# A decoder step's sample search moved from VectorE to ScalarE, and the first loads and some stores of its mixers moved

## What was changed

The samples' search counts by a sum of signs on ScalarE, in three steps for each halving, as the odd prompt tiles already do; its interval is kept with the sign turned. Buffers of the mixers' first loads are opened ahead of both blocks; from the first block's tiles 12 to 14 on, the constants, tile 0's rows and product and the first four weight pieces are loaded into them, and the sample tile's product store is no longer waited for at the end of that block but by its first readers. The even tiles' product is evicted into the mixers' buffer prb. In the first block ScalarE starts on a small Square instead of on a wait for constants, the first 512 columns of a tile go ahead of the next tile's turn, and GpSimd's copies of key pages begin two tiles later. The store of mixer B's gated rows moves from place 42 to 70 for tiles 0 to 5, and the samples' mask stores move.

```diff
+N_AHEAD = 5 + 9 + 3
...
+            def constants_ahead():
...
+            def rows_ahead():
+                sp.wait_ge(S["hT_stored0"], after(16))
+                sp.dma_start(both["hT"][:, :, :].rearrange("p c t -> p (c t)"), io["hT_all"][0:P, :])\
...
+                sp.dma_start(both["pra"][:, :], io["pr_all"][0:P, 0:AW]).then_inc(S["ahead_loaded"], 16)
+
+            def weights_ahead():
+                a, b = B_CUTS[B_TURN[0]]
+                for q in range(4):
+                    sp.dma_start(both["wb"][:, q, :, :],
...
+                if t == NT - 4:
+                    constants_ahead()
+                elif t == NT - 3:
+                    rows_ahead()
+                elif t == NT - 2:
+                    weights_ahead()
+            sp.wait_ge(S["ahead_loaded"], after(16 * (N_AHEAD - 1)))
...
             for k in range(2):
-                sp.wait_ge(S["pr_stored%d" % k], after(16 * len(range(k, NT + 1, 2))))
+                sp.wait_ge(S["pr_stored%d" % k], after(16 * len(range(k, NT, 2))))
...
-            act.wait_ge(S["c0_loaded"], after(32))
+            act.wait_ge(S["n0_ready"], after(1))
+            act.activation(first[:, :], nhalf[:, :], ACT.Square)
             norm(0)
             norm(1)
...
             for t in range(NT + 1):
+                project(t, range(1))
                 if t + 1 <= NT:
                     turn(t + 1)
-                project(t)
+                project(t, range(1, NA))
...
-                if t < len(eighths):
-                    key_pages(pool, *eighths[t])
+                if t >= 2 and t - 2 < len(eighths):
+                    key_pages(pool, *eighths[t - 2])
+            for t in range(NT - 1, len(eighths)):
+                key_pages(pool, *eighths[t])
...
-            add(b + 42, "sp", "store_yb", f)
+            add(b + (70 if f <= FILL + 1 else 42), "sp", "store_yb", f)
...
-                add(b + 8 + 5.5 * k - 21, "sp", "load_w", g, k // 4, k % 4)
+                if g or k >= 4:
+                    add(b + 8 + 5.5 * k - 21, "sp", "load_w", g, k // 4, k % 4)
...
     for k in range(STEPS):
-        add(-203 + 7.92 * k, "dve", "s_count", k)
+        add(-203 + 8.0 * k, "act", "s_signs", k)
+        add(-203 + 8.0 * k + 1.6, "act", "s_side", k)
+        add(-203 + 8.0 * k + 3.2, "act", "s_move", k)
     add(-8, "dve", "s_rank")
     for i in range(HB):
-        add(60 + 10 * i, "sp", "s_store", i)
+        add(71 + 4 * i, "sp", "s_store", i)
...
+            def s_signs(k):
+                if k == 0:
+                    act.wait_ge(S["s_middle"], after(1))
+                else:
+                    act.wait_ge(S["s_moved"], after(k))
+                act.activation(signs[0:SR, :], s_row, ACT.Sign, bias=s_mid, scale=1.0, accum_out=s_cnt)\
+                   .then_inc(S["s_signs_sum"], 1)
+
+            def s_side(k):
+                act.wait_ge(S["s_signs_sum"], after(k + 1))
+                act.activation(side[0:SR], s_cnt, ACT.Sign, bias=kside[0:SR, NT:NT + 1], scale=1.0)\
+                   .then_inc(S["s_side_taken"], 1)
+
+            def s_move(k):
+                act.wait_ge(S["s_side_taken"], after(k + 1))
+                act.activation(s_mid, side[0:SR], ACT.Identity, bias=s_mid, scale=s_halves[:, k + 1:k + 2])\
+                   .then_inc(S["s_moved"], 1)
...
-            def s_count(n):
-                link(dve.tensor_scalar(band[0:SR, :], s_row, s_mid, 0.0, ALU.is_gt, ALU.add, accum_out=s_cnt))
...
```

More of the change, by code:

```diff
@@ L98, in constants @@
     out["cmask"] = np.where(p[None, :] <= p[:, None], 0.0, -BIG).astype(f)
-    out["kside"] = np.tile((np.arange(NT) + 1.0) * P - 2 * TOPK + 0.5, (P, 1)).astype(f)
+    out["kside"] = np.tile(np.append((np.arange(NT) + 1.0) * P, SKEYS) - 2 * TOPK + 0.5, (P, 1)).astype(f)
     out["cdec2"] = np.exp(P * lg)[2 * np.arange(2)[None] + (p[:, None] >= HD)].astype(f)
@@ L139, in turn_half, with shared_buffers, sb, layer0_project @@
     return pe.transpose(out, src, ident)
-def layer0_project(nc, io, S):
+def shared_buffers(nc, ctx):
+    def sb(name, shape):
+        return ctx.enter_context(nc.sbuf_tensor(name, shape, FP))
+    return {"pra": sb("pra", [P, AW]), "hT": sb("hT_ahead", [P, KD, P]), "wb": sb("wb", [P, 4, 2, CH]),
+            "prb": sb("prb", [P, ABW - AW]), "ident": sb("ident", [P, P]), "cmask": sb("cmask_t", [P, P]),
+            "rmask": sb("rmask_t", [P, RH * P]), "qdec": sb("qdec_t", [P, 4 * P]), "kdec": sb("kdec_t", [P, RH]),
+            "cdec2": sb("cdec2_t", [P, 2]), "pow2": sb("pow2_t", [P, STEPS + 1]), "kside": sb("kside_t", [P, NT + 1]),
+            "ropea": sb("ropea_t", [P, 2, NHEADS17, 16]), "ropeb": sb("ropeb_t", [P, 2, HD]),
+            "gng": sb("gng", [P, RH * RV])}
+N_AHEAD = 5 + 9 + 3
+def layer0_project(nc, io, S, both):
     ctx = ExitStack()
@@ L153, in layer0_project @@
         junk = sb("squares", [P, D])
-        pr = sb("pr_out", [P, 2, AW])
-        ident = sb("ident0", [P, P])
+        pr_odd = sb("pr_out", [P, AW])
+        ident = both["ident"]
         nw0 = sb("nw0", [P, KD])
         ssum, rstd, nhalf = sb("ssum0", [P, 2]), sb("rstd0", [P, 2]), sb("nhalf0", [P, 1])
+        first = sb("first_square", [P, 1])
         ptab = sb("ptab0", [1, DB * NPG], I32)
@@ L162, in layer0_project, with pr_of @@
         block = ctx.enter_context(nc.Block())
+        def pr_of(t):
+            return pr_odd if t % 2 else both["prb"]
         def page_of(eng, b, g):
@@ L203, in store @@
                 sp.wait_ge(S["m_evac"], after(NA * (t + 1)))
-                sp.dma_start(io["pr_all"][t * P:(t + 1) * P, 0:AW], pr[:, t % 2, :]).then_inc(S["pr_stored%d" % (t % 2)], 16)
+                done = S["late_rows"] if t == NT else S["pr_stored%d" % (t % 2)]
+                sp.dma_start(io["pr_all"][t * P:(t + 1) * P, 0:AW], pr_of(t)[:, 0:AW]).then_inc(done, 16)
+            def constants_ahead():
+                for dst, src in ((both["rmask"][:, :], io["rmask"]), (both["qdec"][:, :], io["qdec4"]),
+                                 (both["kdec"][:, :], io["kdec"]), (both["cdec2"][:, :], io["cdec2"]),
+                                 (both["pow2"][:, :], io["pow2"]), (both["cmask"][:, :], io["cmask"]),
+                                 (both["kside"][:, :], io["kside"]),
+                                 (both["gng"][:, :], io["gn_ret"].partition_broadcast(P)),
+                                 (both["ropeb"][:, :, :].rearrange("p a d -> p (a d)"), io["ropeb"][0:P, :])):
+                    sp.dma_start(dst, src, allow_slow_non_contiguous=True).then_inc(S["ahead_loaded"], 16)
+                sp.dma_start(both["ropea"][:, :, :, :].rearrange("p a h d -> p (a h d)"), io["ropea"][0:P, :])\
+                  .then_inc(S["ahead_loaded"], 16)
+            def rows_ahead():
+                sp.wait_ge(S["hT_stored0"], after(16))
+                sp.dma_start(both["hT"][:, :, :].rearrange("p c t -> p (c t)"), io["hT_all"][0:P, :])\
+                  .then_inc(S["ahead_loaded"], 16)
+                sp.wait_ge(S["pr_stored0"], after(16))
+                sp.dma_start(both["pra"][:, :], io["pr_all"][0:P, 0:AW]).then_inc(S["ahead_loaded"], 16)
[3 more added lines that the diff above has]
+                    sp.dma_start(both["wb"][:, q, :, :],
+                                 io["w_in_ab"][2 * q * P:2 * (q + 1) * P, a:b].rearrange("(k p) w -> p k w", p=P))\
+                      .then_inc(S["ahead_loaded"], 16)
             rows(0)
@@ L253, in evacuate @@
                     act.wait_ge(S["m_ps"], after(u + 1))
-                    act.copy(pr[:, t % 2, a:b], PA[u % 6][:, 0:b - a]).then_inc(S["m_evac"], 1)
-            act.wait_ge(S["c0_loaded"], after(32))
+                    act.copy(pr_of(t)[:, a:b], PA[u % 6][:, 0:b - a]).then_inc(S["m_evac"], 1)
+            act.wait_ge(S["n0_ready"], after(1))
+            act.activation(first[:, :], nhalf[:, :], ACT.Square)
             norm(0)
@@ L291, in turn, with project @@
                     ins.then_inc(S["xT_ps"], 1)
-            def project(t):
+            def project(t, cuts):
                 pe.wait_ge(S["hT_sb"], after(2 * t + 2))
-                for n, (a, b) in enumerate(A_CUTS):
+                for n in cuts:
+                    a, b = A_CUTS[n]
                     u = NA * t + n
@@ L352, in mixers_order @@
         if 0 <= f < NT:
-            add(b - (83 if f else 101), "sp", "load", f)
+            if f:
+                add(b - 83, "sp", "load", f)
             add(b + 4 if f < 4 else b - 26, "pool", "rope", f)
@@ L387, in mixers_order @@
         if g <= NT:
-            add(b - (60 if g <= TWO_H else 5), "sp", "load_h", g)
+            if g:
+                add(b - (60 if g <= TWO_H else 5), "sp", "load_h", g)
             for k in range(16):
                 add(b + 8 + 5.5 * k, "pe", "project", g, k // 4, k % 4)
-                add(b + 8 + 5.5 * k - 21, "sp", "load_w", g, k // 4, k % 4)
+                if g or k >= 4:
+                    add(b + 8 + 5.5 * k - 21, "sp", "load_w", g, k // 4, k % 4)
```

(77 more changed lines are left out.)

## The computation

```python
def dsa_sample(q, k_new, v_new, iq, ik_new, iw, cache_k, cache_v, cache_kidx, page_table, topk):
    ...
    sc = jnp.where(vis, index_scores(iq, ik_all, iw), -jnp.inf)
    _, sel = lax.top_k(sc, topk)          # topk = 256 of 2,052 keys
    ok = sel <= tpos[None, :, None]
    ...
    return sparse_attend(q, kg, vg, ok)

for layer in range(DEPTH):                # layer 0 is of this kind
    qa, ka, va, iq, ik, iw, za, qb, kb, vb, zb = ab_project(rmsnorm(yp, norm_w[layer]), pos_p, w_in_ab[j])
    oa = dsa_prompt(qa, ka, va, iq, ik, iw, topk_p)
    ob, r_new = retention_chunked(qb, kb, vb, zero_state)
    yp = yp + ab_output(oa, za, ob, zb, gn_ret[j], w_out_ab[j])
    ...                                   # the same for the samples with dsa_sample
```

## Baseline

| | |
|---|---|
| time, median of 3 (lowest to highest) | 3490.69 us (3488.24 to 3498.69) |
| the profiled execution: time, span | 3500.4 us, 3498.8 us |
| TensorE, VectorE, ScalarE, GpSimd busy | 90%, 52%, 39%, 26% |
| granted TensorE clock, mean | 0.954 |
| moved by DMA | 408.21 MB, 117 GB/s |

### Its profile

The page is one execution under the profiler, slowest core; times in us unless marked ns, Lnnn a source line. Parts: engine busy times, 40 slices in busy tenths (PEclk is TensorE's granted clock), DMA queues, the critical chain, the costliest instruction groups (busy, mean ns, idle before and its releaser), DMA issues. The chain is left out here.

```text
span 3498.8 us, 46915 instructions
## 1 busy us (share of the span) xinstructions
PE 3158.2 (90%) x15557; PEld 1727.9 (49%) x15557; DVE 1832.4 (52%) x3700; ACT 1366.4 (39%) x2789; POOL 899.4 (26%) x1776
## 2 busy tenths in 40 slices
PE   7998888989998989978777999999999969898998
PEld 3553443444444444444444444444444446666664
DVE  0000395768887888884231441531522757667663
ACT  1220113666666767677422111121121334434442
POOL 3331133232222212100000000000000367765771
PEclk9999989999999999999978999999999989998999
DMA  5565666654443333310167111021111242234211
GB/s 184 172 189 194 220 213 198 199 159 151 150 146 124 121 113 101 118 47 29 36 234 279 40 57 69 27 67 55 30 61 34 65 157 75 103 97 130 94 61 67
DMA packets 260748, 408.21 MB, mean 117 GB/s; under 512 B 48024, under 2 KB 131393, under 8 KB 259233
## 3 DMA queue, kind: packets, MB, share of 16 engines
q1 hardware_dynamic: 237988, 388.50, 34.3%
q0 software_dynamic: 4096, 8.40, 1.0%
q10 hardware_dynamic: 18432, 8.40, 0.9%
HBM read 324.31 MB, written 103.82 MB: 122 GB/s over the span
## 5 line engine op out<-in xcount | busy, mean ns | idle before, releaser
L2522 PE MATMUL QB<-hT,w_c 128*128 128x512 f32 x1024 | 452.2, 596 | 0.0
L756 PE MATMUL PB<-wb,hT_ahead 128*128 128x512 f32 x832 | 420.5, 632 | 26.9 <-DMA wb<-in_w_in_ab 22.9
L2522 PEld LDWEIGHTS QB<-hT,w_c 128*128 128x128 f32 x1024 | 191.2, 191 | 219.5 <-issue 219.5
L302 PE MATMUL P0A<-w_all,hT 128*128 128x512 f32 (+1 forms) x816 | 267.2, 487 | 0.0
L945 ACT COPY ptT<-PT 128x512 f32<-128x512 f32 (+3 forms) x320 | 164.0, 519 | 250.6 <-PE PT L767 250.3
L2373 PE MATMUL QA<-arena,hT 128*128 128x512 f32 (+1 forms) x768 | 254.0, 486 | 6.7 <-DMA arena<-in_w_in_c 3.1
L3574 PE MATMUL RPJ<-w_co,oT 128*128 128x512 f32 x544 | 248.8, 607 | 4.2 <-ACT oT L3742 3.2
L756 PEld LDWEIGHTS PB<-wb,hT_ahead 128*128 128x128 f32 x832 | 150.4, 200 | 187.5 <-issue 160.0
L903 ACT ACTIVATE signs_out<-isc,mid 128x512 bf16<-128x512 f32 (+6 forms) x168 | 229.5, 1366 | 28.2 <-DVE mid L1046 27.1
L1060 DVE TENSOR_SCALAR_CACHE_REDUCE band<-isc,mid 128x384 bf16<-128x384 f32 (+6 forms) x168 | 236.4, 1407 | 1.3
L3152 POOL TENSOR_SCALAR stat<-stat 128x1 f32<-128x1 f32 x16 | 3.1, 192 | 817.9 <-POOLq L122 817.9
(11 more groups left out here) (539 smaller groups left out, 5319.3 us busy)
## 6 DMA issues: line engine op xcount, KB each, us to landing
wb<-in_w_in_ab SPq DMA_DIRECT2D x272, 512.0 KB, 3.9
out_c_all<-crow SPq DMA_DIRECT2D x256, 64.0 KB, 1.7
out_pr_all<-pr_out SPq DMA_DIRECT2D x17, 546.0 KB, 3.4
pra<-out_pr_all SPq DMA_DIRECT2D x16, 546.0 KB, 4.6
x_rows<-in_x_all SPq DMA_DIRECT2D x17, 512.0 KB, 5.7
out_hT_all<-hT SPq DMA_DIRECT2D x17, 512.0 KB, 2.9
arena<-out_c_all SPq DMA_DIRECT2D x17, 512.0 KB, 5.1
arena<-out_gc_rows SPq DMA_DIRECT2D x17, 512.0 KB, 3.7
```

The source lines that it names most:

```text
L302: ins = pe.matmul(PA[u % 6][:, 0:b - a], hT[:, t % 3, c, :], w_all[:, c, a:b], start=(c == 0), stop=(c == KD - 1))
L756: ins = pe.matmul(b_bank(g, n)[:, :], h_of(g)[:, 2 * q + k, :], wb[:, u % 4, k, :], start=(q == 0 and k == 0), stop=(q == 3 and k == 1))
L2522: ins = pe.matmul(PB[b % 2][:, 0:N], w_c[:, c, b * P:(b + 1) * P], hT[:, c, 0:N], start=(c == 0), stop=(c == KD - 1))
```

## Expected

Up to 1,000 us TensorE, never idle for long, was taken to bound the kernel through its waits; later stages start earlier by 8 + 11 + 17 = 36 us, giving 3,455 us, range 3,434 to 3,474 us.

## Measured

New time over old: 0.9959, so close to no change.

The changed kernel takes 3482.05 us (median of 12 runs, 3472.13 to 3491.76), the kernel before beside it 3496.61 us (12 runs, 3488.24 to 3505.27): a ratio of 0.9959 with a 95% interval of 0.9944 to 0.9975, or 14.6 us between the medians. It is faster, but 36 us had been forecast, and the time lies above the range.

What follows compares the result with a forecast made beforehand.

Steps and rivals of the forecast that it cites:

- The start: Before the first block's first projection: most of TensorE's second wait, 10.6 us, turns into work; 8 us taken.
- TensorE's second wait: Second of two waits before the first projection: 23.1 - 12.5 = 10.6 us, most of it to become work.
- the first wait: First of TensorE's two waits before the first projection, 12.5 us of their 23.1 us.
- The boundary: Between the two blocks: of TensorE's 11.6 us wait and the next weight wait, 11 us go; the block's end stays.
- The fill: Between 400 and 600 us: half of TensorE's 33 us idle, with the clock it costs, about 17 us, goes.
- The search leaves VectorE: Between 400 and 600 us: VectorE loses 56.0 us of scans, of its 143 us there.
- ScalarE has room: Between 400 and 600 us: ScalarE takes about 48 us of scans, some 69 us with small steps, beside 44 us.
- The later stores no longer hold the queue of weights: Between 400 and 600 us: later stores free the weight queue; part of the fill's 17 us, no size of its own.
- The forecast's rival: 24 ScalarE scans each delay an eviction or copy by 2.0 us: 48 us outweigh 36, about 3,503 us; slower given 0.04.

## Review

### Why the forecast had the direction right and the size wrong

**The main cause.** The two parts that bring TensorE's work forward, an earlier start of the first block and loads made ahead for the mixers, gave what was forecast: 19.6 us by TensorE's first turn (transposition) of the mixers' keys, that of tile 0. The stretch behind it, up to the same turn for tile 5, was to become 17 us shorter and became 7.2 us longer (271.9 us against 264.7). That leaves 12.4 us at tile 5, beside 14.6 us between the medians (ratio 0.9959, 0.9944 to 0.9975). Two things make up the 24 us that the stretch missed. In its first part, up to a product that waits for VectorE's row maxima, almost nothing was won: 163.7 us instead of 164.6. That wait ends with a chain of steps through the samples' search, and the search took 86.6 us on ScalarE where it took 85.8 us on VectorE. In its second part 8.1 us were lost (108.2 us instead of 100.1) by the burst of the samples' 16 mask stores: with their old places put back alone, this part took 100.7 us, the whole stretch 263.4 us, 8.5 us less than after the change, and the kernel's ratio was 0.9932 (0.9909 to 0.9955).

**The start: 8 us forecast, 9.1 us found.** Most of TensorE's second wait, 10.6 us, was to turn into work. The first block's last product began at 295.3 us instead of 304.4. The size is in part luck: the second wait still left 3.5 us ahead of the first product, and 2.9 us came from the first wait (12.5, now 9.6 us), for which the forecast had taken nothing.

**The boundary: 11 us forecast, 10.5 us found.** This is the rest of the 19.6 us. TensorE now waits 4.6 us between the blocks instead of 11.6 us, and the weight waits behind, 3.34, 0.72 and 0.61 us before, became two of 1.03 and 1.77 us: 8.9 us less in all. The other 1.6 us are not traced to a wait.

**The fill: 17 us forecast, 7 us lost. This step failed.** It said that between 400 and 600 us half of TensorE's 33 us of idle time, with the clock it costs, would go when the search leaves VectorE and stores come later. It counted idle time and not what each wait ends with, in three parts:

- "The search leaves VectorE", so that its waits go. The wait for retention masks of 6.57 us went. The wait for row maxima did not (5.73 us before, 6.75 after). It was put down to a busy VectorE, but it ends with a chain: 24 halvings of the search, each of which needs the one before, then VectorE's ranking of the samples' keys, six passes of 2.34, 2.34, 4.42, 3.18, 1.22 and 1.22 us in a row, and behind the ranking in VectorE's order the row maxima. A halving took 2.9 us on either engine, so the chain stayed as long, and VectorE sat idle for 6.16 us until ScalarE's last halving. From tile 0 to the product behind this wait TensorE took 160.3 to 164.6 us in all eight traces of this case. With the search put back on VectorE alone, the ratio was 0.9956 (0.9937 to 0.9975) and the stretch to tile 5 268.8 us: the move to ScalarE is worth about nothing, at most 3 us of loss.
- "ScalarE has room." Its busy share allowed 69 us more, but its order did not. It takes its steps in order, and the search's steps stood ahead of the query copies: when the first queries had been turned, at 404.7 us, it was waiting for the search's middle, and then did two halvings of 2.9 us before it copied them at 412.88 us. TensorE waited 7.81 us, and 6.74 us at the next tile, each at the price of a run of products at the lower clock (the four behind the first took 3.62 us instead of 1.88). "PSUM — Partial Sum Buffer" of the Trainium skill, Engine vs sequencer instructions, calls the queues of ScalarE, VectorE and GpSimd strictly first in, first out; the trace agrees, with the copy at 412.88 us behind the search's steps.
- "The later stores no longer hold the queue of weights." That was said of mixer B's gated rows, and for them it held: the weight waits of 6.39 and 3.67 us behind them shrank to at most 0.85 us. But these lie ahead of the wait for row maxima, where most of them came back. With the search on VectorE and the mask stores at their old places, the later stores removed 8.0 us of weight waits (4.86 and 3.15 us) and made the fill only 2.8 us shorter, 261.2 us against 264.0; TensorE waited longer for VectorE's row maxima (10.63 us against 6.38) and retention masks (3.71 us more). And the same diff moved the mask stores, which the forecast left out. They came too close together for a weight load to go between them; the queue took 15.86 us to issue the 16, each about 1 us, and TensorE stood for 11.90 us at the next weights where it had stood for 3.18. The Trainium skill, "DMA: Bandwidth & Descriptors", Rules for kernel authors, says that spreading transfers over several issuing engines brings no bandwidth and only saves the sequencer's issue time. Here the issue time was the cost; spreading was not tried.

**The other side.** The forecast's rival, scans on ScalarE that delay copies, is what happened, but at two places of 7.81 and 6.74 us, not 24 times 2.0 us. Behind those two, no wait of TensorE for one of ScalarE's copies was over 1 us in the fill.

**The sum by parts**, all from the stretch between tiles 0 and 5, one trace each: early loads and start alone 264.0 us (before 264.7), with the later stores of gated rows 261.2, with the burst of mask stores 268.8, with the search on ScalarE 271.9. Second traces of the kernel before and of the loads alone gave 263.3 and 263.2 us, so steps of 3 us are barely above the spread, the burst's 8 us well above it.

**What stays open.** With the mask stores and the search both put back, tile 5 came 24.9 us early, and with the gated rows' stores put back as well 21.1 us; the times gave 0.9954 (0.9934 to 0.9974) and 0.9965 (0.9950 to 0.9980), 16 and 12 us. Part of this is that the lower mean clock was more frequent in the timed runs of these two kernels (7 of 9 and 7 of 10) than in those of the kernel before (13 of 27): among runs of like clock they gained 22 and 18 us, and 14 us in both groups. Behind tile 5 the traces may also flatter the distance: the kernel before was traced in executions of 3500.4 and 3507.15 us, above its median of 3496.2 us, the loads alone in executions of 3472.07 and 3472.72 us, below their median of 3486.3 us. Where the remaining 7 us of the loads went, and why the clock was low more often, was not settled.

### What to carry to other kernels

Before counting a wait as time to be had, follow what it ends with: a search of 24 halvings took 86 us on one engine and 87 us on the other, so moving it did not shorten the wait behind it, and most of the weight waits removed ahead of it came back there. A busy share says how much an engine can take, not where: before moving work to an engine with a low share, list the steps that stand behind it in that engine's order and ask whether the busiest engine waits for one of them. Price each store that a diff moves by the issue time of its queue (16 issues, 15.86 us) and look which load stands behind it. Read a change's parts in the stretch where they act, at a fixed instruction: two executions of one kernel agreed there within 0.6 us, while its timed runs spread over some 20 us.

### What the runs showed of the hardware that was not expected

The last stage, which the change doesn't touch, took one of two courses in the eight traces of the two kernels and the variants between them: 609.3, 609.6, 612.8, 612.9 and 613.0 us between its first and last product in five, 623.3, 623.4 and 627.0 us in three. The two kinds occurred in traces of the kernel before itself. The stretches (length; busy us and instructions of TensorE's products and weight loads, VectorE, ScalarE and GpSimd; clock, DMA share, GB/s), first of the stage's first 80 us and then of the rest, in the second trace of the kernel before:

```profile
2874.10:2954.10 80.00, 74.58 (x558) 51.19 (x558) 54.41 (x91) 35.14 (x79) 60.20 (x157) 0.98 0.34 112
2954.10:3497.40 543.30, 503.63 (x3520) 350.66 (x3519) 336.37 (x609) 215.65 (x466) 331.07 (x837) 0.91 0.26 88
```

and in its first trace:

```profile
2877.70:2957.70 80.00, 74.54 (x558) 51.13 (x559) 54.55 (x91) 35.16 (x79) 60.30 (x157) 0.98 0.35 112
2957.70:3490.70 533.00, 487.86 (x3521) 339.47 (x3519) 336.81 (x609) 215.37 (x466) 332.47 (x837) 0.95 0.27 90
```

The first 80 us are alike on every engine, at a clock of 0.98. Then the same instructions run at a mean clock of 0.91 or 0.95, the levels being 1.2 and 2.4 GHz, and take 10.3 us more at the lower; what the engines did before gives no sign of it in these rows. In the timed runs the same shows as two groups of mean clock over the whole kernel: of 27 runs of the kernel before, 14 at 0.955 to 0.959 have a median of 3490.5 us and 13 at 0.949 to 0.952 one of 3502.1 us. This is as large as the parts of the change, and it is why the medians separate them less well than the traces.
